# Modulation weights in fp32 on the sync queue, and a later start of the input projection's weights

## What was changed

The four first pieces of `w_ada` are loaded as fp32, without conversion, by SyncE: two behind the constants, then the first tile of x, then the other two. Their buffers double from 8 to 16 KB per partition, and the buffer of the later pieces moves by 704 bytes. The first four multiplications take an fp32 silu(c), for which there is a second memset and a second activation. GpSimd waits until piece 1 has landed before it issues the loads of `w_in`, and waits for the last of the four multiplications before a memset in `ufT` (which now overlies a piece's buffer).

```diff
@@ -322,14 +322,15 @@
     lamb = ST("lamb", [128, DEPTH, 4, 64], F32); lamt = ST("lamt", [128, 2, 64], F32)
     lams = ST("lams", [128, 8], F32); neglam = ST("neglam", [128, DEPTH], F32)
     sc_f = ST("sc_f", [128, KD, 2], F32); sc_bf = ST("sc_bf", [128, KD, 32], BF16)
+    sc_w = ST("sc_w", [128, KD, 32], F32)
     wfbd = ST("wfbd", [128, DEPTH, 4, 128], BF16)
     wpw2 = ST("wpw2", [128, 2, 256], BF16)
     epsT = ST("epsT", [128, 1], F32)
     mstage = [ST("mstage%d" % i, [128, 128], F32) for i in range(2)]
 
 
-    wa_first = [AV(i * 8192, (KD, 512), BF16) for i in range(MODS0)]
-    wa_rest = AV(64832, (KD, 512), BF16)
+    wa_first = [AV(i * 16384, (KD, 512), F32) for i in range(MODS0)]
+    wa_rest = AV(65536, (KD, 512), BF16)
     QT_O, KT_O, V_O, UF_O = 0, 18432, 36864, 55584
     MIX_O, WIN_O, Z_O = 73728, 110592, 147456
     QT = AV(QT_O, (4, T), BF16); KT = AV(KT_O, (4, T), BF16)
@@ -513,7 +514,7 @@
         def mod_piece(i, bank):
 
             u = ps.open(("mod", i), bank)
-            w.wait_ge(a_silu_c.sem, a_silu_c.after(0))
+            w.wait_ge(a_silu_c.sem, a_silu_c.after(1))
             if i < MODS0:
                 w.wait_ge(ld_wa0[i].sem, ld_wa0[i].after(0))
             else:
@@ -521,7 +522,7 @@
             w.wait_ge(u.emptied, u.before)
             for k in range(KD):
                 for g in range(4):
-                    ins = e.matmul(u.ap[32 * g:32 * g + 32, 0:128], lhsT=sc_bf[:, k, :], rhs=wa_buf(i)[:, k, g * 128:(g + 1) * 128], start=(k == 0), stop=(k == KD - 1), tile_position=(0, 32 * g))
+                    ins = e.matmul(u.ap[32 * g:32 * g + 32, 0:128], lhsT=(sc_w if i < MODS0 else sc_bf)[:, k, :], rhs=wa_buf(i)[:, k, g * 128:(g + 1) * 128], start=(k == 0), stop=(k == KD - 1), tile_position=(0, 32 * g))
             ins.then_inc(u.filled, 1)
 
         def mod_turn(i, bank):
@@ -924,9 +925,10 @@
             w.wait_ge(d_scaled.sem, d_scaled.after(n_norm(l, n_i, ti) * KD + k))
             e.activation(out=out[:, k, :], in_=tmps[k % 2][:, 0:W], func=AF.Identity, bias=modT[:, l, sec * 8 + k, tile_col(ti):tile_col(ti) + 1]).then_inc(*a_shift.one())
 
-        w.wait_ge(d_eps.sem, d_eps.after(1))
+        w.wait_ge(d_eps.sem, d_eps.after(2))
         w.wait_ge(ld_sc.sem, ld_sc.after(0))
         e.activation(out=sc_bf[:, :, 0:2], in_=sc_f[:], func=AF.Silu).then_inc(*a_silu_c.one())
+        e.activation(out=sc_w[:, :, 0:2], in_=sc_f[:], func=AF.Silu).then_inc(*a_silu_c.one())
 
         nev = [0]
         for l in range(DEPTH):
@@ -1178,6 +1180,7 @@
 
         e.memset(epsT[:], EPS).then_inc(*d_eps.one())
         e.memset(sc_bf[:], 0.0).then_inc(*d_eps.one())
+        e.memset(sc_w[:], 0.0).then_inc(*d_eps.one())
         w.wait_ge(ld_vT.sem, ld_vT.after(0))
         for i in range(MODS0):
             mod_copy(i)
@@ -1437,11 +1440,11 @@
             if i > MODS0:
                 u = ps[("mod", i - 1)]
                 w.wait_ge(u.filled, u.full)
-            landed = ld_wa0[i] if i < MODS0 else ld_wa
+            landed = ld_wa
             e.dma_start(out=wa_buf(i), in_=w_ada_d[l, :, pc * 512:(pc + 1) * 512].rearrange("(k p) n -> p k n", p=128)).then_inc(*landed.one())
 
-        for i in range(MODS0):
-            load_wa(i)
+
+        w.wait_ge(ld_wa0[1].sem, ld_wa0[1].after(0))
         for l in range(DEPTH):
             last = l == DEPTH - 1
             if l:
@@ -1461,6 +1464,9 @@
             if l:
                 for ti in range(NT):
                     w.wait_ge(st_xs[ti].sem, st_xs[ti].after(0))
+            else:
+                u = ps[("mod", MODS0 - 1)]
+                w.wait_ge(u.filled, u.full)
             e.memset(ufT[:, :, N // 2:N // 2 + 1], 0.0).then_inc(*p_fill.one())
 
             def rope_add(ti, ch):
@@ -1532,7 +1538,10 @@
         e.dma_start(out=cmat[:], in_=cmat_d).then_inc(*ld_cmat.one())
         e.dma_start(out=cmatf[:], in_=cmatf_d).then_inc(*ld_cmatf.one())
         e.dma_start(out=vT[:], in_=vecs_d).then_inc(*ld_vT.one())
-        e.dma_start(out=xin1(0), in_=x_tile(x_d, 0)).then_inc(*ld_xin.one())
+        for i in range(MODS0):
+            if i == 2:
+                e.dma_start(out=xin1(0), in_=x_tile(x_d, 0)).then_inc(*ld_xin.one())
+            e.dma_start(out=wa_first[i], in_=w_ada_d[0, :, i * 512:(i + 1) * 512].rearrange("(k p) n -> p k n", p=128)).then_inc(*ld_wa0[i].one())
         e.dma_start(out=ropec[:], in_=ropec_d).then_inc(*ld_ropec.one())
         e.dma_start(out=ropes[:], in_=ropes_d).then_inc(*ld_ropes.one())
         for l in range(DEPTH):
```

## The computation

```python
for l in range(2):
    mod = silu(c) @ w_ada[l] + b_ada[l]            # [6144] for latents, the same with c_ctx for context
    sh1, sc1, g1, sh2, sc2, g2 = split(mod, 6)
    h = rms_norm(x, norm1_g[l]) * (1.0 + sc1) + sh1
    q1, q2, k1, k2, v, uf, uc = split(h @ w_in[l]) # w_in: 1024 x 2304
    y = concat(diff_attention(...), fourier_mix(uf), conformer_conv(uc)) @ w_out[l]
    x = x + g1 * y
    x = x + g2 * swiglu(rms_norm(x, norm2_g[l]) * (1.0 + sc2) + sh2)
return rms_norm(x, final_g)
```

## Where the time went without the edit

| | before |
|---|---|
| median of three runs | 2394.76 us |
| the three runs | 2394.76, 2392.17, 2490.51 us |
| the profiled execution, its own time | 2394.52 us |
| its span, slowest core (all cores) | 2392.9 us (2373.8 to 2392.9) |
| PE busy | 2147.7 us (90%) |
| DVE busy | 1305.9 us (55%) |
| ACT busy | 1090.6 us (46%) |
| share of the chain that ended last in DMA | 7%, of which arena<-w_ada 3% |
| software queue (GpSimd's): packets, MB | 77456, 73.93 |
| hardware queue (SyncE's): packets, MB | 12688, 83.60 |

### Profiler output for the unedited kernel

One profiled execution on the slowest core, in us unless ns is written; L12 is line 12 of the kernel. 1 busy time (PEld: TensorE's weight loads), 2 busy tenths in 40 slices (PEclk: granted clock), 3 DMA queues, 4 the chain that ended last, 5 costly groups with the idle time before them and its releaser, 6 DMA issues.

```text
span 2392.9 us, 38628 instructions; the slowest of 8 cores (2373.8 to 2392.9 us)
## 1 busy us (share of the span) xinstructions
PE 2147.7 (90%) x13964; PEld 926.9 (39%) x13964; DVE 1305.9 (55%) x1768; ACT 1090.6 (46%) x1396; POOL 179.8 (8%) x193
## 2 busy tenths in 40 slices
PE   1997688889899999999994999999989999999994
PEld 0444233322344545545451443222234344444441
DVE  1453587878555434444453555777774544444456
ACT  2453588888755111111112657999975611111113
POOL 2222000000200000000001230000010000000000
PEclk9999899999999999999996999999999999999997
DMA  9612756541452131230119202000037033303203
GB/s 172 126 53 30 112 80 90 90 90 45 147 158 37 18 53 24 30 54 4 24 80 223 60 37 45 28 28 28 28 101 195 8 46 54 50 5 53 27 1 141
DMA packets 90328, 160.00 MB, mean 67 GB/s; under 512 B 4248, under 2 KB 73376, under 8 KB 85792
## 3 DMA queue, kind: packets, MB, share of 16 engines
q0 software_dynamic: 77456, 73.93, 22.6%
q1 hardware_dynamic: 12688, 83.60, 10.3%
HBM read 213.48 MB, written 17.97 MB: 97 GB/s over the span
## 4 chain that ended last, share of the span: by engine, by line
PE 77%; ACT 7%; DMA 7%; issue 4%; DVE 4%; POOL 1%; ACTq 0%; DVEq 0%; SPq 0%; another core or an unknown queue 0%; POOLq 0%
PE ps L852 26%; PE ps L868 14%; PE ps L644 9%; PE ps L630 6%; PE ps L581 5%; PE ps L829 4%; DMA arena<-w_ada 3%; PE ps L658 3%; PE ps L612 2%; ACT arena L1015 2%; DMA arena<-rcp 2%; PE ps L593 2%; PE ps L541 1%; PE ps L604 1%; DMA rcp<-arena 1%
## 5 line engine op out<-in xcount | busy, mean ns | idle before, releaser
L852 PE MATMUL ps<-arena 128*128 128x512 bf16 (+1 forms) x3168 | 659.1, 368 | 10.2 <-ACT arena L1124 10.2
L1015 ACT ACTIVATE arena<-ps 128x1024 bf16<-128x1024 f32 x580 | 560.9, 1023 | 105.7 <-PE ps L630 102.9
L1124 ACT ACTIVATE arena<-ps 128x512 f32<-128x512 f32 (+1 forms) x198 | 113.0, 573 | 806.4 <-PE ps L852 806.3
L852 PEld LDWEIGHTS ps<-arena 128*128 128x128 bf16 x3168 | 310.5, 98 | 349.8 <-issue 16.7
L1408 DVE TENSOR_TENSOR arena<-ps,arena 128x512 bf16<-128x512 f32 (+1 forms) x198 | 130.6, 662 | 491.8 <-PE ps L852 479.7
L644 PE MATMUL ps<-arena 128*128 128x512 bf16 x1160 | 350.1, 389 | 3.2 <-DVE arena L1318 2.6
L868 PE MATMUL ps<-arena 128*128 128x512 bf16 (+1 forms) x1584 | 339.7, 370 | 12.1 <-DVE arena L1424 10.8
L1424 DVE SCALAR_TENSOR_TENSOR arena<-ps,s_modT,arena 128x512 f32<-128x512 f32 (+1 forms) x432 | 302.8, 719 | 42.8 <-PE ps L868 13.3
L1312 DVE SCALAR_TENSOR_TENSOR arena<-arena,s_vT 128x1024 f32<-128x1024 bf16 (+1 forms) x300 | 317.3, 1117 | 0.0
L630 PE MATMUL ps<-arena 64*128 64x256 bf16 x2320 | 229.8, 277 | 38.5 <-ACT arena L1015 35.4
L868 PEld LDWEIGHTS ps<-arena 128*128 128x128 bf16 x1584 | 153.2, 98 | 189.2 <-issue 28.9
(11 more groups left out here) (110 smaller groups left out, 1453.4 us busy)
## 6 DMA issues: line engine op xcount, KB each, us to landing
arena<-w_ffn POOLq DMA_DIRECT2D x30, 1024.0 KB, 18.5
arena<-w_ada POOLq DMA_DIRECT2D x24, 1024.0 KB, 10.6
arena<-rcp SPq DMA_DIRECT2D x34, 512.0 KB, 4.1
arena<-xT SPq DMA_DIRECT2D x8, 2048.0 KB, 13.0
arena<-xs SPq DMA_DIRECT2D x8, 2048.0 KB, 13.0
arena<-w_in POOLq DMA_DIRECT2D x18, 512.0 KB, 48.9
arena<-dft SPq DMA_DIRECT2D x6, 1453.5 KB, 14.1
xs<-arena SPq DMA_DIRECT2D x4, 2048.0 KB, 6.8
```

Source lines behind the costliest of these rows:

```text
L852: ins = e.matmul(u.ap[:, 0:W], lhsT=wb[:, k, jj * 128:(jj + 1) * 128], rhs=h2T[:, k, t0:t0 + W], start=(k == 0), stop=(k == KD - 1))
L1015: e.activation(out=Ebufs[n_s % NE], in_=ps.pair(u.bank), func=AF.Exp, scale=0.125).then_inc(u.emptied, 1)
L1124: e.activation(out=sgs[n_u % 2][:, 0:W], in_=u.ap[:, 0:W], func=AF.Silu).then_inc(u.emptied, 1)
```

## Forecast, written ahead of the run

Transfers bound the first 90 us: the projection should begin at 51 to 62 us, likeliest 56 instead of 61.09, 5 us gained. About 4 to 5 us of 2394.8 remain, giving 2390 us, range 2381 to 2399.

## Measured

New time over old: 1.0053, so slower.

| | before | after |
|---|---|---|
| median of 20 runs | 2394.15 us | 2402.28 us |
| ratio, undisturbed runs | | 1.0053, 95% interval 1.0027 to 1.0079 |
| spans of the eight cores, profiled execution | 2373.8 to 2392.9 us | 2390.1 to 2397.2 us |
| profiled execution, its own time | 2394.52 us | 2399.0 us |

The kernel became 8 us slower, between 0.27 and 0.79% by the interval: small, but on the wrong side of the forecast. A second series on another chip gave 2404.15 against 2395.82 us, ratio 1.0027 (1.0016 to 1.0039).

A forecast was written before the change was run, and what follows sets the result against it.

The forecast's parts named there:

- That the early pieces gain: Head of the kernel: constants and pieces 0 and 1, alone at the sync queue's head, take about 17 us.
- That the fourth piece lands at 38 to 49 us: Head: x and pieces 2 and 3, 6 MB sharing the engines with the projection's weights, land at 38 to 49 us.
- That the fp32 product adds 1 to 2 us: Last modulation product: fp32 matmul of 512 columns at 597 ns, bf16 at about 236, adds 1 to 2 us.
- That the projection's weights no longer hold it back: First projection: its weights start at about 17 us, not behind all four pieces; the earlier wait was 0.74 us.
- That everything behind the first tile moves along unchanged: After the first tile: everything moves forward unchanged, so about 4 to 5 us of the gain remain.
- The way named for the other side: Head: 2 KB rows lose the engines to small packets, 15 us a transfer; piece 3 at 62 us, kernel about 2408.

## Afterwards

### Why the prediction was wrong

The forecast was 2390 us, 5 us faster, with a range from 2381 to 2399; measured were 2402.28 us against 2394.15. The change is slower for two reasons: 3 us because the last of the four modulation products, in fp32, took 3.4 us on the path instead of 0.6, and 4 to 6 us because the attention of layer 0 became longer once the head's weights were loaded in the new way. Nothing was gained against this, as the fourth piece came no earlier. Times below are medians of the eight cores where nothing else is said; the mean core span is the mean over the eight cores and the runs.

- **That the early pieces gain: right, and worthless.** The first product went from 25.5 to 14.9 us and the second from 35.9 to 21.1, but the norm scale needs all four. The queue's head helped the pieces that nobody waits for.
- **That the fourth piece lands at 38 to 49 us: the bad end came true.** Its product starts at 48.7 us, where 48.5 had been. The forecast took the middle of its bounds, about 43. Pieces 0 and 1, alone on the engines, came 6.2 us apart. Pieces 2 and 3, beside the projection's weights, came 10.2 us apart. With those weights held back until all four were there, these two came 8.0 us apart, the fourth product started at 42.1 us, and the projection stalled for its weights instead. The Trainium skill, page "DMA: Bandwidth & Descriptors", section "Queues, rings and completion order", says that each DMA engine alternates between the queues that have work. The spacings agree with it: the pieces stood in order on their queue, and still shared the engines with the other.
- **That the fp32 product adds 1 to 2 us: a term mis-sized.** It added 2.8 us on the slowest core (3.47 against 0.63) and 2.6 in the mean of the cores. The sum compared matmuls of 512 columns (597 ns against 236). But 597 ns is one of the two records that each fp32 matmul has, with its tail: from the start of one such matmul to the next instruction it is 0.86 us, against 0.22 in bf16. At the full clock the product takes 2.00 us (measured where the projection's weights were held back) against 0.69, so that 1.3 us would have been right, inside the 1 to 2, by luck. The other 1.4 us are the clock, which the sum left out: the changed kernel's fourth product took 3.40 us at a granted 0.54, after a wait of 4.69 us for its piece, where before it ran at full clock after 1.90 us. With bf16 products on the same fp32 loads the projection started at 59.9 us instead of 62.7. With the old loads and each bf16 product done four times it started at 62.0 and the mean core span was 2.9 us longer. The Trainium skill, page "FP8 and Floating Point Precision", section "TensorE Precision Notes", speaks of four passes for true fp32. The traces agree, counted from start to start: 0.86 us against 0.22 for 512 columns, and in the product 0.218 us against 0.055 for each group of four matmuls, at the full clock. By an estimate from that rule, four times 0.69, the whole product would take 2.8 us; the measured 2.00 us is less, since the 0.69 holds some 0.2 us of tail that comes once.
- **That the projection's weights no longer hold it back: right.** The waits for them up to the attention were 0.25 us in the mean of the cores where they had been 0.55, and the stage from the projection to the attention took 163.5 us against 163.2.
- **That everything behind the first tile moves along unchanged: wrong, and the step that put the time outside the range.** The attention of layer 0 took 392.2 us instead of 386.5; by an estimate, 2402.28 less these 5.7 is 2396.6, inside the range. The term stood in the sum at nothing, without a reason. Moving the buffers alone changed nothing (ratio 1.0001). With bf16 products on the fp32 loads the mean core span stayed 5.2 us above before, though the head's loss was nearly gone. With the old loads and the longer product the attention didn't grow (378.5 us, and 380.7 with the buffers moved alone, on the same chip). With 19 of the attention's 20 loads of later modulation pieces left out, the difference between the mean core spans of the two kernels fell from 7.3 to 3.4 us, of which the head costs about 2.5. So it is shown that the new way of loading the first pieces makes the attention longer, and that most of this needs the later loads. It arises in TensorE's waits for VectorE's copies of the modulation products and for later pieces, 4.4 us more in the mean of the cores. By what path the head's loads reach them is open.
- **The way named for the other side** was a fourth piece at 62 us, starved by small packets, and 2408 us. The starving was there, at 10 rather than 15 us a piece. The time went to that side mostly for another reason.

### What to carry to other kernels

Look for the last of a group of transfers before moving the first ones forward; while the DMA engines are full, another order or queue only chooses who waits. Take a product's price at the clock it will really have: here the fp32 product that followed a wait of 4.7 us took 1.7 times as long as at the full clock. And where a tuned stage has waits of a few us between engines, as this attention has, no later part may be booked as unchanged to within 5 us: read it on all cores, before and after. One core would not do: in one execution of the kernel before, this stage took from 378.8 to 394.4 us.

### What was not expected of the hardware

SyncE stood still in issuing. In the changed kernel's timeline:

```profile
3.11 1.05 SPq L1544 DMA_DIRECT2D arena<-w_ada  x2
4.20 5.50 SPq L1543 DMA_DIRECT2D arena<-xT  x1
9.75 5.22 SPq L1544 DMA_DIRECT2D arena<-w_ada  x2
15.01 19.45 SPq L1545 DMA_DIRECT2D s_ropec<-ropec  x1
34.51 0.95 SPq L1546 DMA_DIRECT2D s_ropes<-ropes  x1
```

Behind two loads of 1024 rows of 2 KB the issue of x took 5.50 us, and, behind x and two more such loads, that of the rope table 19.45; before, with no modulation weights on this queue, the same issues took 0.43 and 0.66 us. It looks as if an issue is held up by what the queue still has to move, and all later ones with it; no run varied the queue's length alone, so that is a reading and not shown. What these late issues do to the attention was not tested either.

Also, with the converting loads of the kernel before the two cores of a neighbouring pair started their projection 2.2 to 6.5 us apart in 14 of 16 pairs (four profiled executions), while with the fp32 loads it was within about 1 us in 18 of 20 (five executions). Why is open.
